# Round 0's tokens from a one-hot product, a low part behind the last silu product, a mask on VectorE

### What does this kernel compute?

```
bias  = rpb[:, dr, dc]                       # added to the scores; -1e30 outside the column window
s_win = where(col_mask, q @ k + bias, -1e30)

logits = x @ w_router                        # 8 experts, the best two for each token
gates  = softmax(top2(logits))
for e in range(8):
    out += gate[e] * (silu(x @ wg[e]) * (x @ wu[e])) @ wd[e]     # d = 1024, f = 2816, float32
```

### Which lines change?

There are three parts. **Round 0's tokens.** DVE makes three 128 x 128 tables (`first_hot`: 1 where token p stands in slot n of expert 0), and PE multiplies the token rows by them into the banks from which ACT and DVE take `e_x`; the first load of `xg` goes. PE makes the ranks when 16 of the 24 transposes are done, and the other 8 behind them. As `e_x` and its neighbours lie over `xn_tok`, DVE waits for the first two scatters before it writes the low part, and ACT for the others behind its copy. **The end of a round.** The low part of the next round's unit 0, which DVE made at unit 30, is made at unit 31 behind the product of block 5, and the next `e_x` is taken at unit 32 and not 33. **The mask.** DVE adds it in eight pieces in the loop over queries and keys.

```diff
-TURN_NEXT, TAKE_NEXT = 21, 33
+TURN_NEXT, TAKE_NEXT, LATE_LOW = 21, 32, 30
...
-            pool.wait_ge(s_bias, 16 * 2 * HEADS)
-            outside = k_sb[:, C_NEG:C_NEG + GRID_W].unsqueeze(1).to_broadcast([P, HEADS * 6, GRID_W])
-            pool.tensor_tensor(bias, bias, outside, ALU.add).then_inc(bias_ok, 1)
...
-                    ).then_inc(scattered, 16)
-            pool.wait_ge(scattered, 16 * 2 * TILES)
-            pool.dma_start(xg[:, :], e_rows[0:P, :]).then_inc(gathered, 16)
+                    ).then_inc(scattered[t], 16)
+            for t in range(TILES):
+                pool.wait_ge(scattered[t], 16 * 2)
...
             turned_in(1)
+            for t in range(1, TILES):
+                act.wait_ge(scattered[t], 16 * 2)
...
+                if 6 <= n < 14:
+                    if n == 6:
+                        dve.wait_ge(s_bias, 16 * 2 * HEADS)
+                    of = bias[:, 12 * (n - 6):12 * (n - 5), :]
+                    dve.tensor_tensor(of, of, k_sb[:, C_NEG:C_NEG + GRID_W].unsqueeze(1).to_broadcast([P, 12, GRID_W]),
+                                      ALU.add).then_inc(bias_ok, 1)
...
+            for t in range(TILES):
+                dve.tensor_scalar(first_hot[t], k_sb[:, C_IOTA:C_IOTA + P], rk_e[:, t, 0:1], mask[:, t, 0:1],
+                                  ALU.is_equal, ALU.mult).then_inc(first_hot_ok, 1)
...
+            dve.wait_ge(scattered[0], 16 * 2)
             turned_in(1)
...
-                    if u + BLOCK < ROUND or not is_last:
-                        unit_low((u + BLOCK) % ROUND, i + (u + BLOCK) // ROUND)
+                    if u == LATE_LOW:
+                        continue
+                    for n in (u - 1, u) if u == LATE_LOW + 1 else (u,):
+                        if n + BLOCK < ROUND or not is_last:
+                            unit_low((n + BLOCK) % ROUND, i + (n + BLOCK) // ROUND)
...
+            turn_rows(range(4))
             pe.wait_ge(mask_ok, 1)
...
-            pe.wait_ge(hk_ok, 2 * TILES)
+            turn_rows(range(4, 6))
...
-            turn_gathered(16)
+            pe.wait_ge(hk_ok, 2 * TILES)
+            pe.wait_ge(first_hot_ok, TILES)
+            for c_ in range(KC):
+                for t in range(TILES):
+                    ins = pe.matmul(ps[:, 6 + c_ // 4, (c_ % 4) * P:(c_ % 4 + 1) * P], xn_tok[:, t, c_ * P:(c_ + 1) * P],
+                                    first_hot[t], start=(t == 0), stop=(t == TILES - 1))
+            ins.then_inc(xg_turned, 1)
```

More of the change, by code:

```diff
@@ L267, in hybrid_step @@
         last_turned = xg[:, 0:TILES * P]
+        first_hot = last_hot
         def finished(t):
@@ L346, in hybrid_step @@
         lg_ps, mask_ok, rk_ps, rk_ok = sem("logit_ps"), sem("mask_ok"), sem("rank_ps"), sem("rank_ok")
-        route_ok, scattered, back_ok = sem("route_ok"), sem("rows_scattered"), sem("pos_back_ok")
+        route_ok, back_ok = sem("route_ok"), sem("pos_back_ok")
+        scattered = [sem(f"rows_scattered{t}") for t in range(TILES)]
         gathered, xg_turned, xgt_d, xgt_a = (sem(n) for n in ("gathered", "xg_turned", "xg_t_dve", "xg_t_act"))
@@ L353, in hybrid_step @@
         pos_ok, weights_ok, last_ok = sem("pos_ok"), sem("weights_ok"), sem("last_row_ok")
+        first_hot_ok = sem("first_hot_ok")
         last_hot_ok, last_ps, last_t_ok = sem("last_hot_ok"), sem("last_hot_turned"), sem("last_turned_ok")
@@ L728, in _ @@
             pool.wait_ge(weights_ok, 1)
+            pool.wait_ge(xg_turned, 1)
             for t in range(TILES):
@@ L739, in _ @@
                                            max_val=EXPERTS * P * TILES - P)
-                pool.wait_ge(gathered, i * 16 + 16)
                 pool.wait_ge(xg_turned, i + 1)
@@ L1812, in _ @@
                     pe.wait_ge(ctx_ok, 1)
-                    pe.wait_ge(bias_ok, 1)
+                    pe.wait_ge(bias_ok, 8)
                     scores(0)
@@ L1904, in _, with turn_rows @@
             ins.then_inc(lg_ps, 1)
[L1905 to L1909, removed]
+            def turn_rows(of):
+                for n in of:
+                    t, hf = n // 2, n % 2
+                    for k in range(4):
+                        ins = turn(ps[:, n, k * P:(k + 1) * P], hn_t[:, 4 * hf + k, TOK[t]:TOK[t] + P])
+                    ins.then_inc(hk_ps, 1)
+            turn_rows(range(4))
             pe.wait_ge(mask_ok, 1)
@@ L1976, in one_round @@
                     if u == TURN_NEXT and not is_last:
-                        turn_gathered(i * 16 + 32)
+                        turn_gathered(i * 16 + 16)
                     if u == TURN_NEXT and is_last:
```

### What did one profiled run look like?

One profiled execution on the slowest core, in us unless ns is written; L12 is line 12 of the kernel. 1 busy time (PEld: TensorE's weight loads), 2 busy tenths in 40 slices (PEclk: granted clock), 3 DMA queues, 4 the chain that ended last, 5 costly groups with the idle time before them and its releaser, 6 DMA issues.

```text
span 1768.0 us, 21257 instructions
## 1 busy us (share of the span) xinstructions
PE 1650.9 (93%) x7918; PEld 1291.5 (73%) x7918; DVE 1086.9 (61%) x999; ACT 908.5 (51%) x957; POOL 144.5 (8%) x98
## 2 busy tenths in 40 slices
PE   4999988999998899998499999999999999999996
PEld 2455537888887889774488788888888888878875
DVE  1324134344324632542587979888898979797996
ACT  2252124233323422321466868687777768686863
POOL 2000000200000300000120000000000000000285
PEclk8999998999999899999599999999999999999999
DMA  9979942782342632401598999999999999999992
GB/s 348 334 253 321 333 159 98 272 311 93 98 143 69 146 108 80 148 1 64 222 339 298 396 349 395 350 391 383 355 392 347 395 340 397 348 396 345 396 379 72
DMA packets 241854, 471.18 MB, mean 267 GB/s; under 512 B 29196, under 2 KB 72424, under 8 KB 241800
## 3 DMA queue, kind: packets, MB, share of 16 engines
q1 hardware_dynamic: 227808, 435.19, 68.6%
q0 software_dynamic: 8064, 28.94, 4.4%
q10 hardware_dynamic: 5928, 6.30, 1.2%
HBM read 447.29 MB, written 23.11 MB: 266 GB/s over the span
## 4 chain that ended last, share of the span: by engine, by line
PE 85%; DVE 6%; issue 4%; ACT 3%; DMA 1%; POOL 0%; SPq 0%; DVEq 0%; ACTq 0%; POOLq 0%
PE ps L1935 28%; PE ps L1948 11%; PE ps L1727 11%; PE ps L1694 6%; PE ps L1744 5%; PE ps L1602 5%; PE ps L1783 3%; PE ps L1710 2%; PE ps L1627 2%; PE ps L1884 2%; DVE e_lo L1453 2%; PE ps L1821 2%; ACT e_hi L1072 2%; PE ps L1852 1%; PE ps L1803 1%
## 5 line engine op out<-in xcount | busy, mean ns | idle before, releaser
L1453 DVE TENSOR_TENSOR e_lo<-e_raw,e_hi 128x2048 fp32r<-128x2048 f32 (+1 forms) x324 | 690.6, 2156 | 107.0 <-ACT e_hi L1072 103.8
L1072 ACT ACTIVATE e_hi<-e_raw 128x2048 fp32r<-128x2048 f32 (+1 forms) x324 | 569.3, 1772 | 110.7 <-PE ps L1935 90.7
L1935 PE MATMUL ps<-e_hi,e_x 128*128 128x512 f32 (+1 forms) x1728 | 512.4, 376 | 7.3 <-DVE e_x L1515 7.3
L1935 PEld LDWEIGHTS ps<-e_hi,e_x 128*128 128x128 f32 x1728 | 317.3, 189 | 67.4 <-issue 11.0
L1935 PE MATMUL ps<-e_lo,e_x 128*128 128x512 f32 (+1 forms) x864 | 322.3, 373 | 0.0
L1948 PE MATMUL ps<-e_hi,e_h 128*128 128x512 f32 x792 | 221.6, 391 | 0.0
L1935 PEld LDWEIGHTS ps<-e_lo,e_x 128*128 128x128 f32 x864 | 163.8, 190 | 27.2
L1727 PE MATMUL ps<-split,hi_x 128*128 128x512 f32 (+1 forms) x576 | 172.0, 383 | 5.1 <-DVE lo_x L1330 5.1
L1948 PEld LDWEIGHTS ps<-e_hi,e_h 128*128 128x128 f32 x792 | 147.4, 188 | 29.6
L1948 PE MATMUL ps<-e_lo,e_h 128*128 128x512 f32 x396 | 122.0, 389 | 0.0
L1727 PEld LDWEIGHTS ps<-split,hi_x 128*128 128x128 f32 x576 | 103.7, 190 | 24.5 <-issue 5.3
(11 more groups left out here) (274 smaller groups left out, 1865.8 us busy)
## 6 DMA issues: line engine op xcount, KB each, us to landing
e_raw<-in_moe_w_gate_dram SPq DMA_DIRECT2D x90, 1024.0 KB, 10.8
e_raw<-in_moe_w_up_dram SPq DMA_DIRECT2D x90, 1024.0 KB, 11.0
e_raw<-in_moe_w_down_dram SPq DMA_DIRECT2D x90, 1024.0 KB, 10.8
ring<-in_w_mod_dram SPq DMA_DIRECT2D x36, 1024.0 KB, 7.2
mod_extra<-in_w_mod_dram SPq DMA_DIRECT2D x12, 1024.0 KB, 7.4
e_rows<-route POOLq DMA_DIRECT2D x8, 1536.0 KB, 24.5
ring<-in_w_qkv_dram SPq DMA_DIRECT2D x6, 2048.0 KB, 9.0
ring<-in_w_in_dram SPq DMA_DIRECT2D x5, 2048.0 KB, 12.2
```

The lines of the kernel that those rows point to most:

```text
L1072: act.activation(high_part(c), raw(c), ACT.Copy).then_inc(hi_ok, 1)
L1453: dve.tensor_tensor(low_part(c), raw(c), high_part(c).bitcast(F32), ALU.subtract).then_inc(lo_ok, 1)
L1935: ins = pe.matmul(out, e_x[:, xt, ci, :], wt[:, kk, :], start=(ci == 0 and m == 0), stop=(ci == KC - 1 and m == 2))
```

### How long did it take before?

| | |
|---|---|
| median of 3 runs | 1771.53 us (1769.23 to 1773.59) |
| the profiled execution | 1769.89 us |
| its span, first to last instruction | 1768.0 us |
| busy share of the span: PE, DVE, ACT, POOL | 93%, 61%, 51%, 8% |
| chain that ended last, by engine | PE 85%, DVE 6%, issue 4%, ACT 3%, DMA 1% |
| mean granted clock of PE, as a share of 2.4 GHz | 0.972 |

### What was predicted before the run?

The prediction took PE, 85% of the last-ended chain, as the bound. Terms of 9.6 + 10.6 + 0.5 = 20.7 us off 1769.89 gave 1749.2, and 1.64 us for the median gave 1751 us, range 1743 to 1761.

### Faster or slower?

The edit saved 1.4% of the run time.

| | before | after |
|---|---|---|
| median | 1772.01 us (1769.23 to 1773.59, 4 runs) | 1746.02 us (1744.54 to 1750.62, 4 runs) |
| ratio | | 0.9863, 95% interval 0.9846 to 0.9879 |
| the profiled execution | 1769.89 us | 1744.54 us |
| its span | 1768.0 us | 1743.0 us |

By the ratio the kernel is 24.3 us faster (1772 x 0.0137; 21 to 27 us by the interval); the forecast was 1751 us in a range of 1743 to 1761.

The account below looks back on a forecast made before the run.

Parts of the forecast that it names:

- main case: Whole kernel: the three terms hold, forecast 1751 us; 1746 to 1756 us was given chance 0.60.
- the sum: Whole kernel: 9.6 us at round ends, 10.6 us ahead of round 0 and 0.5 us for the mask, 20.7 us.
- End of a round: Eight round boundaries: PE's waits for the product and `e_x` go, saving 1.2 us each, 9.6 us; bounds 5.2 to 14.2.
- The new wait: At a round's end, ahead of unit 34: PE would wait 0.62 us for the low part of `e_h`.
- The weights as a second bound: Expert rounds, rival: DMA of weights takes back the rounds' gain, 1760.4 us, or 1756 with half; chance 0.14 together.
- Ahead of round 0: From ranks to first expert matmul: round 0 starts at 872.6, not 883.17, saving 10.6 us.
- its bounds: One-hot product ahead of round 0: takes 5.3 to 10.7 us, depending on the clock.
- the last eight transposes help the product: Ahead of round 0: transposes raise PE's clock, so the product would not run at the lower clock throughout.
- the wait for the first two scatters: Ahead of round 0, before DVE's low part: no time counted; late scatters were in a rival, 1754 us, chance 0.10.
- The clock at the start of round 0: Start of round 0: a kept-up clock could save up to 1.8 us, none counted; in a 1744 us rival, chance 0.07.
- The mask: Loop over queries and keys: PE's 0.52 us wait from POOL's mask goes, saving 0.5 us, between 0 and 0.9.

Follow-up runs that it names:

- the second execution: The unchanged changed kernel profiled again, with the experiments: span 1747.20 us; the median of its repeat runs was 1746.08 us.
- the delays: The changed kernel plus four or eight idle DVE multiplications in the last norm (0.84 or 1.68 us): medians 1753.75 and 1751.10 us.
- the best version: The changed kernel with `e_h`'s low part ahead of unit 1's, and units 4 and 5's low parts behind `e_x` ahead of round 0: 1735.71 us.

### Why was the prediction right?

The time lies in the range, at the edge of the 1746 to 1756 that the forecast gave its main case. The mechanism of the two large terms held; what the rest of the time did, the prediction did not have. In the first profile the gain is 25.0 us: 1.7 up to the logits, 11.2 to the first expert matmul, 1.6 in the first block, 9.2 in the rounds and 1.2 behind them, where the sum had 0.5, 10.6, 0, 9.6 and 0. In the second it is 20.8 us, the forecast's 20.7 almost exactly, but as -0.6, 10.8, -1.0, 9.2 and 2.4. That agreement of the whole is luck; that of the second and fourth term is not.

- **End of a round, 9.6 us.** Right: 9.2 us in the rows, 10.6 us for the part alone. Rounds of 94.7 us, no wait for the product, none for `e_x`, a new one for `e_h`: all as forecast. The new wait was sized 0.62 us and reads 0.78 us, so the term came out 0.4 us too large.
- **The weights as a second bound.** Right to be kept as a rival only. The DMA share read 1.01 at 372 GB/s and 1.02 at 377 GB/s, and PE alone filled 749.12 us of 749.12 once the new wait was gone. The Trainium skill's figure of about 358 GB/s for one core (DMA: Bandwidth & Descriptors, "Where 436 GB/s comes from") does not bind here; the measurement decides.
- **Ahead of round 0, 10.6 us.** Right in size: 11.2 us and 10.8 us in two executions, 9.2 us for the part alone. DVE takes the ranks 3.23 us earlier (857.51 against 860.74); the prediction's 860.0 and the 1.71 us by which this execution is ahead at the logits make 2.45. The tables take 0.78 us from 857.80 to the next operation, not 0.6. The product takes 8.5 us, between its bounds, and 5.6 us in the second execution. That the last eight transposes help the product did not show in the first profile: it began at half the clock (0.50 for 5.16 us). DVE's low parts and the product's copy tie in the first execution; in the second DVE is later, as forecast. The path that the prediction put at nothing is the wait for the first two scatters: it ended last in the second execution, by 0.17 us, and by up to 0.76 us in four of the experiments.
- **The clock at the start of round 0.** "I count none of it, since PE stands idle for about 3 us" put at nothing what has two outcomes: 22.38 us for the first block, 1.64 us less than before, when the gap is 2.65 us, and 25.06 us when it is 5.68 us.
- **The mask, 0.5 us.** The mis-sized term. The stall is 0.89 us in the rows, and the part alone gives 3.9 us. The prediction priced the stall, 0.5 us. What makes the rest is not shown: parts of it stand ahead of the mask and far behind it, in code that was not changed. That it comes from the clock's falls at other places is argued from the delays, whose medians rose by several times their length; part of that, too, stands ahead of the delay. Even this stage is not fixed: in the changed kernel's second execution it takes 75.51 us (582.39 to 657.90) with no wait of PE in it, more than the 75.14 us before. Nor did the prediction price the last stretch of the table, 1.2 to 2.4 us shorter in the changed kernel and with each part alone. In the kernel before, the clock falls in it once (0.88 granted from 1699.48 to 1711.85); why there, no run was made to show.

### What carries over to other kernels?

In a stretch where the matrix engine works in short bursts, one program's time can differ by several microseconds from execution to execution; judge a small edit there by many runs, and before crediting the edit read the granted clock of the stretch and how much of the difference stands ahead of the edit. When a wait is removed, list what now stands ahead of the next consumer on the same engine: here the order of two low parts held another 8 us. Semaphores for each piece of a transfer pay where the first user needs only the first piece.

### What did the runs show of the hardware?

- A wait costs more than its row says. Eight waits of 0.78 us were worth 8.4 us, 1.05 us each. Matmul rows overlap: at the end of a round one starts 0.22 us after the other (1154.51 and 1154.73 in the changed kernel) and lasts 0.39 us, so idle time is counted from 0.17 us too late. The rest, some 0.1 us, fits the first pair behind the wait, 0.70 us where others take 0.62. That is argued from the rows, not tried. Three other kernels show an excess as well: over the 93.64 us of a round without waits, 1.12 us of wait costs 1.33 us (759.76 / 8), two waits of 1.16 us together 1.74 us (763.01 / 8), and two of 1.78 us together 2.21 us (766.76 / 8).
- With delays of 0.84 and 1.68 us ahead of the router the medians rose by 7.7 and 5.0 us; how much of that the delays caused is open.
- The same code met a granted clock of 1.00 in one execution and 0.82 in another (45 to 62 us), and the matmuls behind it started at 56.96 and 60.67.
- A scatter of 128 rows landed 7.22 us after its issue, in the best version's profile.
- A DMA share of 1.01 was no limit: the same weights came in 93.64 us a round (749.11 / 8) instead of 95.8 (766.76 / 8).
